# Attention scores from four 64x64 tiles, and the softmax division on GpSimd, in a two-layer hybrid encoder

## The chip, the cores and the metric

One core of a Trainium2 chip runs the whole program. The metric is device time in microseconds of one execution. Five engines run their own instruction streams and meet at semaphores: TensorE (PE; PEld is its weight load), VectorE (DVE), ScalarE (ACT), GpSimd (POOL) and SyncE (SP), which issues most of the transfers.

## The reference

The reference is one inference step of a two-layer encoder. The tokens are 16 learned meta tokens with 512 prompt frames, and 64 sample frames of another stream: 592 in all. In each layer a projection feeds three branches (attention, a short convolution, a Conformer convolution), which are gated, merged and followed by a convolutional feed-forward block. The change lies within attention:

```python
def sink_softmax(s, sink):
    m = jnp.maximum(jnp.max(s, axis=-1, keepdims=True), sink)
    e = jnp.exp(s - m)
    return e / (jnp.sum(e, axis=-1, keepdims=True) + jnp.exp(sink - m))
...
    s = jnp.einsum('nbqhgd,nbkhd->nbhgqk', qb, kb).astype(jnp.float32) * ATTN_SCALE
    s = jnp.where(valid[None, :, None, None, None, :], s, NEG_BIG)
    sink = sinks.astype(jnp.float32).reshape(N_KV_HEADS, GROUP)[None, None, :, :, None, None]
    p = sink_softmax(s, sink)
    o = jnp.einsum('nbhgqk,nbkhd->nbqhgd', p.astype(v.dtype), vb)
```

There are 16 query heads of 64 numbers in two groups of eight, each group with one head of keys and values. A chunk of 64 queries sees its own keys and those of the two chunks before.

## The kernel before

All arrays run token-minor: a tile has 128 channels on its partitions and tokens along its free axis. The long stretches of the program are panels of projection weights on TensorE (L493), which keep it busy; the attention stage of each layer lies between two such stretches, from about 202 to 278 us in layer 0 and from 1415 to 1491 us in layer 1.

The stage runs over ten chunks of queries, `n` = 0 to 9: the meta tokens' chunk, eight of the prompt, and the sample's. They have 16, 80, 144 and seven times 192 keys. Each chunk is done for both groups `v` = 0, 1, which makes 20 steps a layer. Each engine has a program of its own, whose order is written out by hand and staggered by steps:

- GpSimd, `stage`: copies the chunk's rotated queries from `X` into a block-diagonal tile at `O_QS` (L427 and L428, the two 64-row halves). The rest of that tile was set to zero once a layer (L387). `qs_done` counts the steps staged.
- TensorE, `attention`: the scores of a step (L573: four matmuls, each of 128 rows, which are the 64 numbers of two heads, by 128 columns, the 64 queries of both), then the values of the step three before (L605), then the transposes of the step two before (`turn`, L588 and L590). A matmul of plain float32 leaves two records.
- VectorE, `attention`: for chunk `n` the denominators of chunk n-1 (L1274 adds the sink's exponential to the sums, L1276 takes the reciprocal, L1279 multiplies the probabilities by it in place), the maxima of chunk n (L1252, with L1257 and L1259 for the sink), the second half of the transposed probabilities out of PSUM (`copy_rest`, L1268), and the remainder of the outputs (`outputs_lo`, L1287).
- ACT, `attention`: the outputs of the step three before out of PSUM (L887), the first half of the transposed probabilities of the step two before (`copy_first`, L879), then the sink's exponential (L865) and the four exponentials with their sums (L868).

The probabilities of a group stay in one buffer from the exponentials to the transposes, so a step of the same group can follow only when they have been turned. Semaphores `s_done`, `p_done`, `rinv_done`, `pn_done`, `t_done`, `pt1_done`, `pt2_done`, `o_done`, `oh_done` and `ol_done` count the scores, exponentials, reciprocals, divisions, transposes, their two copies, the outputs and their two parts. After the last chunk, `attention_end` weaves the last steps into parts of a gate panel (`gate_part`, L493).

Of the kernel before, what the change touches and what calls it, by code (L numbers as in the profile page):

```python
# [76 lines left out]
O_KD, O_VV, O_QS, O_P, O_PT1, O_PT2 = 0, 1440, 3488, 4512, 6048, 7072  # L77
# [98 lines left out]
def encoder(nc, weights, xt, vecs, consts, kcache, vcache, cfhist, spill, y, kp, vp, scp, cfp, ffp, ks, vs):  # L176
# [5 lines left out]
    def sem(name):  # L182
        return ctx.enter_context(nc.semaphore(name))
# [26 lines left out]
    def view(off, n):  # L210
        return scr[:, off:off + n]
# [81 lines left out]
    zero_qs = sem("zero_qs")  # L293
    qs_done = sem("qs_done")
# [70 lines left out]
    def _(pool):  # L365
# [4 lines left out]

        pool.dma_start(vs[:, 0:WINDOW - DEC_SEQ, :], vcache[:, DEC_SEQ:WINDOW, :]).then_inc(vs_out, 16)
        for l in range(DEPTH):
# [14 lines left out]
            nc.gpsimd.memset(view(O_QS, 1024), 0.0).then_inc(zero_qs, 1)  # L387
            pool.wait_ge(zero_qs, l + 1)
            plain()
# [24 lines left out]
            def stage(c, n):  # L414

                q0 = chunk_span(c)[0]
                for v in range(N_KV):
                    if isinstance(c, int) and c == 0:
                        pool.wait_ge(qrot, l * KT + (4 * (v + 1) + 2))
                    pool.wait_ge(s_done, l * 20 + n * 2 + v + 1)  # L420
                    plain()
                    dst = view(O_QS + 512 * v, 512).rearrange("p (i n) -> p i n", i=4)
                    if isinstance(q0, int):
                        src = X[:, 4 * v:4 * v + 4, q0:q0 + 64]
                    else:
                        src = X[:, 4 * v:4 * v + 4, bass.ds(q0, 64)]
                    nc.gpsimd.tensor_copy(dst[0:64, :, 0:64], src[0:64, :, :])  # L427
                    nc.gpsimd.tensor_copy(dst[64:128, :, 64:128], src[64:128, :, :]).then_inc(qs_done, 1)  # L428

            for c in range(3):  # L430
                stage(c, c)
            with pool.Fori(3, N_CHUNK) as c:
                stage(c, c)
            stage(CHUNKS - 1, CHUNKS - 1)
# [46 lines left out]
    def _(pe):  # L481
# [82 lines left out]
        def scores(l, c, n, v):  # L564
            k0, nk = chunk_span(c)[1:]
            it = l * 20 + n * 2 + v
            pe.wait_ge(qs_done, it + 1)
            pe.wait_ge(p_done, it + 1)
            nk = max(nk, 128)
            for i in range(4):  # L570
                keys = KD[:, v, k0:k0 + nk] if isinstance(k0, int) else \
                    view(O_KD, 1440)[:, bass.ds(k0 + 720 * v, nk)]
                last = nc.tensor.matmul(PS[:, 2 * v + i // 2, 256 * (i % 2):256 * (i % 2) + nk],  # L573
                                        view(O_QS + 512 * v + 128 * i, 128), keys, start=True, stop=True)
            last.then_inc(s_done, 1)

        def turn(l, c, n, v):

            nk = chunk_span(c)[2]
            n1, n2 = key_split(c)  # L580
            it = l * 20 + n * 2 + v
            pe.wait_ge(pn_done, it + 1)
            pe.wait_ge(pt1_done, it + 1)
            if n2:
                pe.wait_ge(pt2_done, it2(l, n, v) + 1)
            for i in range(4):
                P = view(O_P + 768 * v + 192 * i, 192)
                last = nc.tensor.transpose(PS[0:n1, 4, 128 * i:128 * i + 128], P[:, 0:n1], ident)  # L588
                if n2:
                    last = nc.tensor.transpose(PS[0:n2, 5, 128 * i:128 * i + 128], P[:, n1:nk], ident)  # L590
            last.then_inc(t_done, 1)

        def values(l, c, n, v):
# [7 lines left out]
            for j, (nn, o) in enumerate(((n1, O_PT1), (n2, O_PT2))):  # L601
                for r in range(2):
                    if nn:
                        probs = scr[0:nn, o + 512 * v:o + 512 * v + 512].rearrange("p (i r n) -> p i r n", i=2, r=2)[:, :, r, :]
                        last = nc.tensor.matmul(PS[64 * r:64 * r + 64, 6 + v, 0:256], VV[0:nn, vt, j, 64 * v:64 * v + 64], probs,  # L605
                                                start=(j == 0), stop=(j == (1 if n2 else 0)))
# [415 lines left out]
    def _(dve):  # L1022
# [88 lines left out]
        for l_ in range(DEPTH):  # L1111
            V.tensor_scalar(nsink[:, 8 * l_:8 * l_ + 8], col(l_, "sink", 0, 8), -1.0, None, ALU.mult).then_inc(nsink_done, 1)
        dve.wait_ge(nsink_done, DEPTH)
        for l in range(DEPTH):
# [155 lines left out]
            def denominators(n, v):  # L1270
                nk = chunk_span(n)[2]
# [3 lines left out]
                dve.wait_ge(den_done, it + 1)  # L1275
                V.reciprocal(rinv[:, v, :], sums[:, v, :]).then_inc(rinv_done, 1)  # L1276
                dve.wait_ge(rinv_done, it + 3)
                probs = view(O_P + 768 * v, 768).rearrange("p (i n) -> p i n", i=4)[:, :, 0:nk]
                V.tensor_tensor(probs, probs, rinv[:, v, :].rearrange("p (i o) -> p i o", o=1).to_broadcast([128, 4, nk]),  # L1279
                                ALU.mult).then_inc(pn_done, 1)  # L1280
# [9 lines left out]
            def attention(n):  # L1290
# [4 lines left out]
                if has(n - 1):  # L1295
                    copy_rest(n - 1, 0)
                    denominators(n - 1, 1)
# [362 lines left out]
```

## Time and profile before

| what | us |
|---|---|
| median of three runs | 2451.64 |
| lowest and highest run | 2451.43, 2455.76 |
| the profiled execution, its own time | 2451.63 |
| its span in the trace | 2450.4 |
| PE busy in the span | 2396.0 (98%) |
| DVE busy | 1652.9 (67%) |
| ACT busy | 842.4 (34%) |
| POOL busy | 109.6 (4%) |

The span runs from the first to the last instruction that the profiler recorded; the execution's own time is 1.2 us longer. Times in rows are counted from the span's start. Shares over the whole span hide the attention stage, which is about 6% of it: a stretch of its own has to be asked for. A busy PE is not PE at its peak, since the ends of matmuls are modelled. In a timeline, what stands in brackets is the idle time of the engine ahead of the instruction and what ended it.

### The profile page before, as it was taken

How to read it: one execution, taken by the hardware profiler on the slowest of the kernel's cores; microseconds unless marked ns; L12 is line 12 of the kernel's file. 1: busy time of each engine (PE TensorE's matmuls, PEld its weight loads, DVE VectorE, ACT ScalarE, POOL GpSimd, SP SyncE). 2: the span in 40 equal slices, each digit the busy share in tenths (PEclk: the TensorE clock that was granted, in tenths of full speed). 3: DMA queues.
4: the chain of work that ended last, by engine and by line, in shares of the span. 5: the costliest groups of instructions: out<-in, count | busy, mean ns of one | idle time of the engine just before them, and what ended most of it. 6: DMA issues, size and time to landing. Idle time of an engine off the chain costs nothing.

```text
span 2450.4 us, 45650 instructions
## 1 busy us (share of the span) xinstructions
PE 2396.0 (98%) x17474; PEld 2354.0 (96%) x17474; DVE 1652.9 (67%) x2472; ACT 842.4 (34%) x1602; POOL 109.6 (4%) x199
## 2 busy tenths in 40 slices
PE   6999999999999999999999999999999999999997
PEld 6997899999999999999999978999999999999996
DVE  8888888875435663645788888888754366556376
ACT  4126422223423432423431273222243244334243
POOL 0023100000000000000000231000000000000000
PEclk9999999999999999999999999999999999999998
DMA  4221122222232222222232201222222322222223
GB/s 182 86 86 37 36 84 85 79 78 78 95 98 87 78 86 78 77 86 78 88 122 79 94 19 60 77 86 77 81 83 92 102 86 78 85 78 86 78 82 105
DMA packets 57367, 204.22 MB, mean 83 GB/s; under 512 B 8142, under 2 KB 8238, under 8 KB 57006
## 3 DMA queue, kind: packets, MB, share of 16 engines
q1 hardware_dynamic: 52560, 190.03, 23.1%
q0 software_dynamic: 4704, 12.79, 1.8%
q8 instruction: 68, 1.11, 0.2%
q14 instruction: 35, 0.29, 0.0%
HBM read 193.14 MB, written 8.50 MB: 82 GB/s over the span
## 4 chain that ended last, share of the span: by engine, by line
PE 92%; DVE 4%; issue 1%; ACT 1%; DMA 0%; DVEq 0%; ACTq 0%; SPq 0%
PE ps L493 85%; PE ps L522 5%; PE ps L588 1%; DVE w_lo L1026 1%; ACT w_hi L760 1%; PE ps L573 1%; DVE scratch L1279 1%; PE ps L605 1%; PE ps L533 0%; DVE score_max L1252 0%; PE ps L590 0%; DVE scratch L1268 0%; DVE branch_lo L1287 0%; DVE scratch L1040 0%; DVE x_q_merged L1518 0%
## 5 line engine op out<-in xcount | busy, mean ns | idle before, releaser
L760 ACT ACTIVATE w_hi<-raw 128x1024 fp32r<-128x1024 f32 x348 | 368.9, 1060 | 1231.2 <-PE ps L493 1161.3
L493 PE MATMUL ps<-xn_hi,w_hi 128*128 128x296 f32 (+1 forms) x3584 | 779.1, 299 | 2.6 <-DVE w_lo L1026 2.6
L493 PE MATMUL ps<-xn_hi,w_lo 128*128 128x296 f32 (+1 forms) x3584 | 778.8, 299 | 0.0
L493 PE MATMUL ps<-xn_lo,w_hi 128*128 128x296 f32 (+1 forms) x3584 | 774.3, 297 | 0.0
L1026 DVE TENSOR_TENSOR w_lo<-raw,w_hi 128x1024 fp32r<-128x1024 f32 x350 | 428.7, 1225 | 494.1 <-ACT w_hi L760 493.0
L493 PEld LDWEIGHTS ps<-xn_hi,w_hi 128*128 128x128 f32 x3584 | 583.2, 189 | 4.3 <-DVE w_lo L1026 2.7
L493 PEld LDWEIGHTS ps<-xn_lo,w_hi 128*128 128x128 f32 x3584 | 582.8, 189 | 0.0
L493 PEld LDWEIGHTS ps<-xn_hi,w_lo 128*128 128x128 f32 x3584 | 579.8, 189 | 0.0
L493 PE MATMUL ps<-branch_hi,w_hi 128*128 128x296 f32 (+1 forms) x1296 | 282.7, 299 | 0.4
L493 PE MATMUL ps<-branch_hi,w_lo 128*128 128x296 f32 (+1 forms) x1296 | 281.6, 299 | 0.0
L493 PE MATMUL ps<-branch_lo,w_hi 128*128 128x296 f32 (+1 forms) x1296 | 279.9, 297 | 0.0
L1076 DVE SCALAR_TENSOR_TENSOR cf_acc<-glu,vec,cf_acc 128x622 f32<-128x622 f32 x352 | 279.9, 863 | 0.0
L493 PEld LDWEIGHTS ps<-branch_hi,w_hi 128*128 128x128 f32 x1296 | 211.0, 189 | 2.4 <-DVE w_lo L1026 1.8
L493 PEld LDWEIGHTS ps<-branch_lo,w_hi 128*128 128x128 f32 x1296 | 210.7, 189 | 0.0
L493 PEld LDWEIGHTS ps<-branch_hi,w_lo 128*128 128x128 f32 x1296 | 209.7, 189 | 0.0
L1463 DVE SCALAR_TENSOR_TENSOR scratch<-scratch,vec 128x594 f32<-128x594 f32 x176 | 147.3, 837 | 36.6 <-ACT scratch L987 29.9
L1509 DVE TENSOR_TENSOR x_q_merged<-x_q_merged,ps 128x592 f32 (+1 forms) x48 | 36.7, 765 | 133.4 <-PE ps L493 122.9
L987 ACT ACTIVATE scratch<-scratch,vec 128x594 f32<-128x594 f32 x88 | 69.9, 795 | 160.7 <-DVE scratch L1486 97.1
L1062 DVE SCALAR_TENSOR_TENSOR cf_acc<-glu,vec,cf_acc (+1 forms) x128 | 110.9, 867 | 16.9 <-DVE cf_acc L1062 13.6
L522 PE MATMUL ps<-xn_hi,w_hi 128*128 128x296 f32 (+1 forms) x192 | 45.7, 321 | 17.4 <-DVE w_lo L1026 11.3
L868 ACT ACTIVATE scratch<-ps,neg_max 128x192 f32<-128x192 f32 (+3 forms) x160 | 59.5, 381 | 0.0
L573 PE MATMUL ps<-scratch 128*128 128x192 f32 (+2 forms) x320 | 54.7, 314 | 3.7 <-ACT scratch L868 3.7
(160 smaller groups left out, 2173.3 us busy)
## 6 DMA issues: line engine op xcount, KB each, us to landing
raw<-in_weights SPq DMA_DIRECT2D x350, 512.0 KB, 3.2
spill<-x_q_merged POOLq DMA_DIRECT2D x2, 2368.0 KB, 9.3
x_q_merged<-spill POOLq DMA_DIRECT2D x16, 296.0 KB, 3.1
x_q_merged<-in_xt SPq DMA_DIRECT2D x4, 592.0 KB, 8.1
out_y<-x_q_merged SPq DMA_DIRECT2D x8, 296.0 KB, 2.3
scratch<-scratch POOLq DMA_DIRECT2D x64, 18.5 KB, 2.8
con<-in_consts SPq DMA_DIRECT2D x1, 592.0 KB, 11.3
vec<-in_vecs SPq DMA_DIRECT2D x1, 576.0 KB, 5.6
```

The source lines that it names most:

```text
L493: last = nc.tensor.matmul(out[:, h, :], a[:, s, wk], b[:, k, t0 + h * n:t0 + (h + 1) * n], start=(k == 0 and j == 0), stop=(k == nk - 1 an ...
L522: last = nc.tensor.matmul(outs[p][:, h, :], a[:, p, wk], b[:, k, t0 + h * n:t0 + (h + 1) * n], start=(k == 0 and j == 0), stop=(k == nk - ...
L573: last = nc.tensor.matmul(PS[:, 2 * v + i // 2, 256 * (i % 2):256 * (i % 2) + nk], view(O_QS + 512 * v + 128 * i, 128), keys, start=True, ...
L588: last = nc.tensor.transpose(PS[0:n1, 4, 128 * i:128 * i + 128], P[:, 0:n1], ident)
L760: nc.scalar.activation(wh[:, s, :], raw[:, s, :], ACT.Copy).then_inc(hi_done, 1)
L868: last = nc.scalar.activation(view(O_P + 768 * v + 192 * i, nk), PS[:, 2 * v + i // 2, 256 * (i % 2):256 * (i % 2) + nk], ACT.Exp, bias=nm ...
L987: nc.scalar.activation(dst, src[:, 0:S_OUT], ACT.Identity, bias=0.0, scale=col(l, "ffw", m * 3)) \
L1026: return V.tensor_tensor(wl[:, s, :], raw[:, s, :], f(wh[:, s, :]), ALU.subtract).then_inc(lo_done, 1)
L1062: V.scalar_tensor_tensor(tile(acc, m), src, col(l, "cfw", m * CF_K + k), tile(acc, m), ALU.mult, ALU.add).then_inc(tap_glu, 1)
L1076: V.scalar_tensor_tensor(a, tile(G, 2 * g + t, k, CF_OUT), col(l, "cfw", k + (2 * g + t) * CF_K), a, ALU.mult, ALU.add).then_inc(tap_rest[ ...
L1463: V.scalar_tensor_tensor(dst, src[:, k:k + S_OUT], col(l, "ffw", m * 3 + k), dst, ALU.mult, ALU.add) \
L1509: V.tensor_tensor(halves(kept_tile(X, m, l)), halves(kept_tile(X, m, l)), d_tile(d0 + n + j, half(l)), ALU.add) \
```

## The change

Scores: each step's four matmuls of 128x128 become eight of 64x64, straight from the rotated queries in `X`. A tile is a half of the array's rows (`r`, the head's 64 numbers, in the upper or the lower half of `X`'s partitions) and a half of its columns (`e`, the 64 queries of a head in the tile beside it). The four tiles follow each other in the order (0,0), (1,1), (0,1), (1,0), and the two row halves write to different PSUM banks. The staging tile, its memset, the copies on GpSimd and both their semaphores are gone; TensorE waits for the rotated queries itself, at the first chunk. Heads lie in another order in PSUM, so the sinks are negated in four pieces a layer, and the values read the probabilities in another pattern.

Division: the multiply by the reciprocal moves from VectorE to GpSimd, 20 a layer in a row of their own. TensorE's transposes and VectorE's next reciprocal of the group wait for it through `pn_done`. On VectorE, the second group's addition and reciprocal now stand ahead of the first group's copy.

```diff
-O_KD, O_VV, O_QS, O_P, O_PT1, O_PT2 = 0, 1440, 3488, 4512, 6048, 7072
+O_KD, O_VV, O_P, O_PT1, O_PT2 = 0, 1440, 4512, 6048, 7072
...
+        nc.gpsimd.sem_inc(pn_done, 2)
         pool.dma_start(vs[:, 0:WINDOW - DEC_SEQ, :], vcache[:, DEC_SEQ:WINDOW, :]).then_inc(vs_out, 16)
...
-            nc.gpsimd.memset(view(O_QS, 1024), 0.0).then_inc(zero_qs, 1)
-            pool.wait_ge(zero_qs, l + 1)
-            plain()
             pool.wait_ge(glu_first, l + 1)
...
-            def stage(c, n):
-
-                q0 = chunk_span(c)[0]
+            def divide(n, v):
+
+                nk = chunk_span(n)[2]
+                pool.wait_ge(rinv_done, l * 20 + n * 2 + v + 3)
+                pool.wait_ge(p_done, l * 20 + n * 2 + v + 3)
+                plain()
+                probs = view(O_P + 768 * v, 768).rearrange("p (i n) -> p i n", i=4)[:, :, 0:nk]
+                nc.gpsimd.tensor_tensor(probs, probs, rinv[:, v, :].rearrange("p (i o) -> p i o", o=1)
+                                        .to_broadcast([128, 4, nk]), ALU.mult).then_inc(pn_done, 1)
+
+            for n in range(CHUNKS):
                 for v in range(N_KV):
-                    if isinstance(c, int) and c == 0:
-                        pool.wait_ge(qrot, l * KT + (4 * (v + 1) + 2))
-                    pool.wait_ge(s_done, l * 20 + n * 2 + v + 1)
-                    plain()
-                    dst = view(O_QS + 512 * v, 512).rearrange("p (i n) -> p i n", i=4)
...
-                    nc.gpsimd.tensor_copy(dst[0:64, :, 0:64], src[0:64, :, :])
-                    nc.gpsimd.tensor_copy(dst[64:128, :, 64:128], src[64:128, :, :]).then_inc(qs_done, 1)
-
-            for c in range(3):
-                stage(c, c)
-            with pool.Fori(3, N_CHUNK) as c:
-                stage(c, c)
-            stage(CHUNKS - 1, CHUNKS - 1)
+                    divide(n, v)
...
         def scores(l, c, n, v):
-            k0, nk = chunk_span(c)[1:]
-            it = l * 20 + n * 2 + v
-            pe.wait_ge(qs_done, it + 1)
-            pe.wait_ge(p_done, it + 1)
+            q0, k0, nk = chunk_span(c)
+            if n == 0:
+                pe.wait_ge(qrot, l * KT + (4 * (v + 1) + 2))
+            pe.wait_ge(p_done, l * 20 + n * 2 + v + 1)
             nk = max(nk, 128)
-            for i in range(4):
-                keys = KD[:, v, k0:k0 + nk] if isinstance(k0, int) else \
-                    view(O_KD, 1440)[:, bass.ds(k0 + 720 * v, nk)]
-                last = nc.tensor.matmul(PS[:, 2 * v + i // 2, 256 * (i % 2):256 * (i % 2) + nk],
-                                        view(O_QS + 512 * v + 128 * i, 128), keys, start=True, stop=True)
+            for i in (0, 2):
+                for r, e in ((0, 0), (1, 1), (0, 1), (1, 0)):
+                    last = nc.tensor.matmul(PS[64 * e:64 * e + 64, 2 * v + r, 128 * i:128 * i + nk],
+                                            X[64 * r:64 * r + 64, 4 * v + i + e, q0:q0 + 64],
+                                            KD[64 * r:64 * r + 64, v, k0:k0 + nk], start=True, stop=True)
             last.then_inc(s_done, 1)
...
-            pe.wait_ge(pn_done, it + 1)
+            pe.wait_ge(pn_done, it + 3)
...
-                        probs = scr[0:nn, o + 512 * v:o + 512 * v + 512].rearrange("p (i r n) -> p i r n", i=2, r=2)[:, :, r, :]
+                        probs = scr[0:nn, o + 512 * v:o + 512 * v + 512] \
+                            .rearrange("p (h i e n) -> p i h e n", h=2, i=2, e=2)[:, :, :, r, :]
...
         for l_ in range(DEPTH):
-            V.tensor_scalar(nsink[:, 8 * l_:8 * l_ + 8], col(l_, "sink", 0, 8), -1.0, None, ALU.mult).then_inc(nsink_done, 1)
+            for e in range(2):
+                for r in range(2):
+                    there = nsink[64 * e:64 * e + 64, 8 * l_:8 * l_ + 8].rearrange("p (v h i) -> p v h i", v=2, h=2)[:, :, r, :]
+                    here = col(l_, "sink", 0, 8)[64 * r:64 * r + 64, :].rearrange("p (v i e) -> p v i e", v=2, i=2)[:, :, :, e]
+                    last = V.tensor_scalar(there, here, -1.0, None, ALU.mult)
+            last.then_inc(nsink_done, 1)
...
                 V.tensor_tensor(sums[:, v, :], sums[:, v, :], es[:, v, :], ALU.add).then_inc(den_done, 1)
                 dve.wait_ge(den_done, it + 1)
+                dve.wait_ge(pn_done, it + 1)
                 V.reciprocal(rinv[:, v, :], sums[:, v, :]).then_inc(rinv_done, 1)
-                dve.wait_ge(rinv_done, it + 3)
-                probs = view(O_P + 768 * v, 768).rearrange("p (i n) -> p i n", i=4)[:, :, 0:nk]
-                V.tensor_tensor(probs, probs, rinv[:, v, :].rearrange("p (i o) -> p i o", o=1).to_broadcast([128, 4, nk]),
-                                ALU.mult).then_inc(pn_done, 1)
...
                 if has(n - 1):
+                    denominators(n - 1, 1)
                     copy_rest(n - 1, 0)
-                    denominators(n - 1, 1)
```

TensorE, a step in the middle of the stage, before: the scores L573, the values L605 and the first transposes L588, L590.

```order
L573 MATMUL ps<-scratch 128x192 [waits p_done,qs_done]
L573 MATMUL ps<-scratch 128x192 x3
L605 MATMUL ps<-scratch 64x256 [waits ol_done,pt2_done,pt1_done]
L605 MATMUL ps<-scratch 64x256 x3
L588 MATMUL ps<-con,scratch 96x128 [waits pt2_done,pt1_done,pn_done]
L590 MATMUL ps<-con,scratch 96x128
```

The same place after (L560 scores, L594 values, L576 and L578 transposes):

```order
L560 MATMUL ps<-scratch,x_q_merged 64x192 [waits p_done]
L560 MATMUL ps<-scratch,x_q_merged 64x192 x7
L594 MATMUL ps<-scratch 64x256 [waits ol_done,pt2_done,pt1_done]
L594 MATMUL ps<-scratch 64x256 x3
L576 MATMUL ps<-con,scratch 96x128 [waits pt2_done,pt1_done,pn_done]
L578 MATMUL ps<-con,scratch 96x128
```

The order of scores, values and transposes stays; the scores have twice the matmuls and one wait less.

VectorE, a steady chunk before, from the first group's denominators to the remainder of the outputs (L1274 addition, L1276 reciprocal, L1279 multiply, L1252 to L1259 maxima, L1268 copy, L1287 outputs):

```order
L1274 TENSOR_TENSOR exp_sums<-exp_sums,sink_exp 128x4 [waits p_done]
L1276 RECIPROCAL inv_den<-exp_sums 128x4 [waits den_done]
L1279 TENSOR_TENSOR scratch<-scratch,inv_den 128x768 [waits rinv_done]
L1252 TENSOR_REDUCE score_max<-ps 128x4 [waits s_done]
L1257 SCALAR_TENSOR_TENSOR neg_max<-score_max,neg_sink 128x4 [waits p_done,mx_done]
L1259 TENSOR_TENSOR sink_diff<-neg_max,neg_sink 128x4 [waits nm_done]
L1268 COPY scratch<-ps 96x512 [waits o_done,t_done]
L1274 TENSOR_TENSOR exp_sums<-exp_sums,sink_exp 128x4 [waits p_done]
L1276 RECIPROCAL inv_den<-exp_sums 128x4 [waits den_done]
L1279 TENSOR_TENSOR scratch<-scratch,inv_den 128x768 [waits rinv_done]
L1287 TENSOR_TENSOR branch_lo<-ps,branch_hi 128x4x64 [waits oh_done]
```

The same stretch after (L1267 addition, L1270 reciprocal, L1246 to L1253 maxima, L1262 copy, L1277 outputs):

```order
L1267 TENSOR_TENSOR exp_sums<-exp_sums,sink_exp 128x4 [waits p_done]
L1270 RECIPROCAL inv_den<-exp_sums 128x4 [waits pn_done,den_done]
L1246 TENSOR_REDUCE score_max<-ps 128x4 [waits s_done]
L1251 SCALAR_TENSOR_TENSOR neg_max<-score_max,neg_sink 128x4 [waits p_done,mx_done]
L1253 TENSOR_TENSOR sink_diff<-neg_max,neg_sink 128x4 [waits nm_done]
L1267 TENSOR_TENSOR exp_sums<-exp_sums,sink_exp 128x4 [waits p_done]
L1270 RECIPROCAL inv_den<-exp_sums 128x4 [waits pn_done,den_done]
L1262 COPY scratch<-ps 96x512 [waits o_done,t_done]
L1277 TENSOR_TENSOR branch_lo<-ps,branch_hi 128x4x64 [waits oh_done]
```

Both multiplies are gone, the reciprocals wait for `pn_done`, and the second group's addition and reciprocal stand ahead of the copy that they followed.

GpSimd, the last chunk's copies and the first exports of keys before:

```order
L427 COPY scratch<-x_q_merged 64x4x64
L428 COPY scratch<-x_q_merged 64x4x64
L427 COPY scratch<-x_q_merged 64x4x64
L428 COPY scratch<-x_q_merged 64x4x64
L441 DMA out_kp<-scratch 64x128
L443 DMA out_ks<-scratch 64x128
```

The whole stage of a layer after, up to the same exports (L417 is the division):

```order
L417 TENSOR_TENSOR scratch<-scratch,inv_den 128x4x16
L417 TENSOR_TENSOR scratch<-scratch,inv_den 128x4x16 [waits rinv_done,p_done]
L417 TENSOR_TENSOR scratch<-scratch,inv_den 128x4x80 [waits rinv_done,p_done] x2
L417 TENSOR_TENSOR scratch<-scratch,inv_den 128x4x144 [waits rinv_done,p_done] x2
L417 TENSOR_TENSOR scratch<-scratch,inv_den 128x768 [waits rinv_done,p_done] x14
L429 DMA out_kp<-scratch 64x128 [waits krot,cache_in]
```

Forty copies of a layer became twenty multiplies, and the exports follow the last of them.

## Rows read from the trace of the kernel before

**Rows 1.** the page's chain that ended last: its shares of the span by engine

```profile
PE 92%; DVE 4%; issue 1%; ACT 1%; DMA 0%; DVEq 0%; ACTq 0%; SPq 0%
```

**Rows 2.** windows: stretch, length, busy us of PE, PEld, DVE, ACT, POOL; clock, DMA

```profile
202.00:278.00 76.00, 70.18 (x503) 53.69 (x503) 64.20 (x163) 54.12 (x224) 24.61 (x45) 1.00 0.06 16
1415.00:1491.00 76.00, 70.19 (x505) 53.71 (x504) 64.20 (x163) 54.11 (x224) 24.58 (x45) 1.00 0.06 16
237.02:251.49 14.47, 13.58 (x98) 10.46 (x97) 13.92 (x33) 10.66 (x44) 5.07 (x8) 1.00 0.00 1
```

**Rows 3.** timeline (start, duration, instruction): scores of group 0, chunks 2, 3, 4, 9

```profile
212.26 1.15 PE L573 MATMUL ps<-scratch 128*128 128x144 f32 x8
...
216.85 1.54 PE L573 MATMUL ps<-scratch 128*128 128x192 f32 x8
...
223.29 1.47 PE L573 MATMUL ps<-scratch 128*128 128x192 f32 x8
...
258.63 1.47 PE L573 MATMUL ps<-scratch 128*128 128x192 f32 x8
```

**Rows 4.** timeline: VectorE over one steady chunk

```profile
245.61 0.15 DVE L1274 TENSOR_TENSOR exp_sums<-exp_sums,sink_exp 128x4 f32<-128x4 f32 x1
...
245.79 0.18 DVE L1276 RECIPROCAL inv_den<-exp_sums 128x4 f32<-128x4 f32 x1
...
246.01 1.19 DVE L1279 TENSOR_TENSOR scratch<-scratch,inv_den 128x768 f32<-128x768 f32 x1
...
251.91 0.42 DVE L1287 TENSOR_TENSOR branch_lo<-ps,branch_hi 128x256 f32 x1
...
252.85 0.15 DVE L1274 TENSOR_TENSOR exp_sums<-exp_sums,sink_exp 128x4 f32<-128x4 f32 x1
```

**Rows 5.** timeline: first transpose, ACT's copy, exponentials and output copy of that chunk

```profile
247.25 0.31 PE L588 MATMUL ps<-con,scratch 128*96 128x128 f32 x1 [0.38 <-DVE scratch L1279]
...
248.45 0.59 ACT L879 ACTIVATE scratch<-ps 96x512 f32<-96x512 f32 x1 [1.05 <-PE ps L590]
...
249.03 0.41 ACT L868 ACTIVATE scratch<-ps,neg_max 128x192 f32<-128x192 f32 x1
...
250.80 0.38 ACT L887 ACTIVATE branch_hi<-ps 128x256 f32 x1
```

**Rows 6.** timeline: the same steps two chunks after the start, with fewer keys

```profile
215.17 0.36 ACT L868 ACTIVATE scratch<-ps,neg_max 128x144 f32<-128x144 f32 x1
...
216.22 0.63 PE L588 MATMUL ps<-con,scratch 128*80 128x128 f32 x4
...
216.59 0.38 ACT L887 ACTIVATE branch_hi<-ps 128x256 fp32r<-128x256 f32 x1
...
216.89 0.59 ACT L879 ACTIVATE scratch<-ps 80x512 f32<-80x512 f32 x1
217.00 0.42 DVE L1287 TENSOR_TENSOR branch_lo<-ps,branch_hi 128x256 fp32r<-128x256 f32 x1
217.34 0.15 DVE L1274 TENSOR_TENSOR exp_sums<-exp_sums,sink_exp 128x4 f32<-128x4 f32 x1
```

**Rows 7.** timeline: two of GpSimd's copies, alone and beside VectorE's multiply

```profile
218.65 0.40 POOL L427 COPY scratch<-x_q_merged 64x256 f32 x1 [1.86 <-PE ps L573]
...
246.43 1.03 POOL L428 COPY scratch<-x_q_merged 64x256 f32 x1
```

**Rows 8.** timeline: the values of one step on TensorE, and the next transpose

```profile
242.33 1.08 PE L605 MATMUL ps<-scratch 96*64 96x256 f32 x8
...
243.34 0.32 PE L588 MATMUL ps<-con,scratch 128*96 128x128 f32 x1
```

**Rows 9.** timeline: the last chunk's multiply of group 0 and its transposes

```profile
267.32 0.96 DVE L1279 TENSOR_TENSOR scratch<-scratch,inv_den 128x768 f32<-128x768 f32 x1
...
268.34 0.33 PE L588 MATMUL ps<-con,scratch 128*128 128x128 f32 x1
```

**Rows 10.** timeline: VectorE's idle time at the program's head

```profile
23.48 3.85 DVE L1044 RECIPROCAL scratch<-scratch 128x592 f32<-128x592 f32 x1 [2.01 <-ACT scratch L782]
```

More of the change, by code:

```diff
@@ L292, in encoder @@
     vt_ps = sem("vt_ps")
-    zero_qs = sem("zero_qs")
-    qs_done = sem("qs_done")
     s_done = sem("s_done")
@@ L412, in _ @@
                     partners(m % 2)
-            def stage(c, n):
-                q0 = chunk_span(c)[0]
-                for v in range(N_KV):
-                    if isinstance(c, int) and c == 0:
-                        pool.wait_ge(qrot, l * KT + (4 * (v + 1) + 2))
-                    pool.wait_ge(s_done, l * 20 + n * 2 + v + 1)
-                    plain()
-                    dst = view(O_QS + 512 * v, 512).rearrange("p (i n) -> p i n", i=4)
[L423 to L426, printed above, removed]
-                    nc.gpsimd.tensor_copy(dst[0:64, :, 0:64], src[0:64, :, :])
-                    nc.gpsimd.tensor_copy(dst[64:128, :, 64:128], src[64:128, :, :]).then_inc(qs_done, 1)
-            for c in range(3):
-                stage(c, c)
-            with pool.Fori(3, N_CHUNK) as c:
-                stage(c, c)
-            stage(CHUNKS - 1, CHUNKS - 1)
+            def divide(n, v):
[7 more added lines that the diff above has]
+            for n in range(CHUNKS):
+                for v in range(N_KV):
+                    divide(n, v)
             pool.wait_ge(krot, l * 2 + 2)
@@ L1270, in denominators @@
             def denominators(n, v):
-                nk = chunk_span(n)[2]
                 it = l * 20 + n * 2 + v
```

## The prediction, made before the changed kernel ran

> **What bounds the kernel now.** I read the chain of waits first: TensorE carries 92% of it and VectorE (DVE) 4% [rows 1]. The change touches only the attention stage, so I looked at each layer's attention stage by windows: 76 us each, and the two layers agree to 0.02 us in every engine's busy time [rows 2]. Whatever the change does, it does twice. A window of 14.47 us over two steady chunks shows VectorE busy for 13.92 us, TensorE 13.58, ACT 10.66, GpSimd (POOL) 5.07 [rows 2]. "Busy" of TensorE holds the modelled tails of matmuls; it waits there in fact, as the 0.38 us ahead of a transpose shows, released by VectorE's multiply [rows 5]. So the stage is paced by VectorE's queue. A chunk is 7.24 us, from one sink addition of group 0 (L1274, 245.61) to the next (252.85) [rows 4]. The starts of group 0's scores give the pace of the whole stage: 4.59 us from chunk 2 to 3's scores, 6.44 to the next, then 35.34 us for five chunks from 223.29 to 258.63, 7.07 each [rows 3].
>
> The profiled execution took 2451.63 us, the median of three is 2451.64: the two are the same number, and I add to it.
>
> **The change, part by part.**
>
> *VectorE loses the multiply.* Two multiplies a chunk of 0.96 to 1.19 us [rows 4, 9] leave its queue, about 2.15 us, so its own work falls to some 5.1 of 7.24 us. It no longer paces the stage. The second reciprocal ahead of the first copy moves work within that slack and costs nothing by itself; its cover is these 2 us.
>
> *GpSimd gains the multiply.* 20 a layer, on an engine that then has nothing else in this stage. The trace has no two-input operation on GpSimd, so I bound it. A copy of 64x256 takes 0.40 us [rows 7]. One that shared its time with VectorE's multiply ended at 247.46, 0.26 us after the multiply's end at 247.20 [rows 4, 7]: so I read 0.26 us of the 0.40 as streaming 256 elements and 0.14 as fixed. With two inputs read one after the other, 768 elements are 2 x 3 x 0.26 + 0.14 = **1.70 us**. From below: 3 x 0.26 + 0.14 = 0.92 us if the second input were free (VectorE itself needs 0.96). From above: six whole copies, 2.40 us. I take 1.70, since the copy is the only row of that engine on the same data, and a second input is a second read.
>
> The Trainium skill, "GPSIMD Engine Reference", section 4.1, advises against this very move: two-input elementwise work belongs on VectorE, GpSimd being about 2x slower; no row here shows it. Twice the 0.96 us of VectorE would be 1.92 us, and the sum below would come to 2458.2 us instead. Section 3.1 of the same page gives 2.6 cycles an element at 1.2 GHz, an estimate of 1.66 us ahead of any fixed cost.
>
> *The new chain.* With VectorE out of the way, the time of a chunk is a loop through five engines' hand-overs, for group 0: sink addition and reciprocal, 0.36 us (245.61 to 245.97) [rows 4]; GpSimd picks it up: between 0.05 us (VectorE's multiply ends at 247.20, TensorE starts at 247.25) and 0.26 (scores end at 218.39, copy at 218.65) [rows 3 to 5, 7], taken 0.17; the multiply X; 0.05 less overlap to the transposes, 0.02; transposes to ACT's copy 1.20 (247.25 to 248.45); copy to exponentials 0.58; exponentials to ACT's output copy 1.77 (249.03 to 250.80) [rows 5]; that copy and hand-over 0.40; VectorE's remainder and second copy, up to the next sink addition 0.94 (251.91 to 252.85) [rows 4]. Sum 5.44 + X = **7.14 us** against 7.07 now. The multiply that VectorE loses comes back, longer, on the chain.
>
> - Five steady chunks: 5 x 7.14 = 35.70 against 35.34, **+0.36**.
> - Into chunk 3 to 4 (144 keys, X = 6 x 0.26 x 0.75 + 0.14 = 1.31): 5.44 + 1.31 = 6.75 against 6.44, **+0.31**.
> - One chunk earlier (80 keys, no second copy; X = 0.79): 0.36 + 0.17 + 0.79 + 0.02 + 0.67 (transposes to copy) + 0.58 + 1.42 (exponentials to output copy) + 0.41 + 0.34 (to the sink addition) = 4.76 against 4.59, **+0.17** [rows 3, 6].
> - The end: the transposes of the last chunk's group 0 start at 268.34, right behind the multiply that starts at 267.32 [rows 9]. On GpSimd it starts some 0.13 later and takes 1.70: 269.17, **+0.83**, with only the projection panel behind it, which cannot go ahead of it in TensorE's order. Group 1's division falls under that panel.
>
> Per layer +1.67, two layers **+3.3 us: 2455.0**. Each further us of X costs 5 + 0.75 + 0.42 + 1 = 7.2 us a layer, 14.3 in all.
>
> *The scores.* 8 matmuls of 64x64 take the place of four of 128x128, with half the zeros gone. In the loop above they are beside the chain, if the four tiles run together. What the trace shows is that two column tiles do: the values' 8 records of 256 columns take 1.08 us [rows 8], where the scores' 8 records of only 192 columns, one after the other, take 1.47 [rows 3]. No row shows two row halves at once. The loop through TensorE is 0.36 + 0.17 + X + 0.02 + 0.9 (transposes) + S + 1.08 (values) + 1.20 + 0.60 = 4.33 + X + S; with four tiles together S is about half of 1.47, 0.75, and the loop 5.1 + X: below the chain. With two at a time S stays 1.4 to 1.47 and it is 5.75 + X.
>
> *Staging and memset go.* 40 copies a layer vanish; scores no longer wait for GpSimd, but in the steady state they didn't end a wait. The copies and the multiply slowed each other (1.19 for 0.96, 1.03 for 0.40) [rows 4, 7]; that is inside the 7.24, not extra. The memset of the staging tile stands far ahead of the stage, under the panels, on an engine that the page shows busy for 4%: nothing. GpSimd's queue: the exports of keys and values now stand behind the divisions; they are waited for only by the next stage's weights, tens of us later. The transposes' wait moves from VectorE's count to GpSimd's, and behind it on TensorE stand the next scores: that is the loop just priced. The sinks' eight small operations in place of two stand at the program's head, where VectorE has 2.01 us of idle time at 23.48 [rows 10]: nothing, at most 6 x 0.15 [rows 4] if that cover is gone.
>
> **The rivals.**
>
> A, slower: *GpSimd's multiply is dearer.* Speaks for it: two reads, a broadcast operand, and the page named above; against: nothing but the copy's row. From X = 1.81 the loss passes 0.2%, which is 4.9 us and about what a measurement can tell here. At twice VectorE's 0.96, 1.92 us, it is 2458.2; at 2.40 it is 2455.0 + 0.70 x 14.3 = 2465.0. Chance 0.25.
>
> B, the tiles don't do what they say: *two run at a time, or one.* Two: 7.45 a chunk, +0.31 x 5 and about 0.6 for the earlier chunks, per layer +2.2: 2459.4. One: TensorE has 2 x (2.6 + 1.0 + 0.9) = 9.0 a chunk, about +12 a layer: 2480. For it: no row has row halves side by side. Against: column tiles do it. Chance 0.13, of which one at a time 0.03. The Trainium skill, "TensorEngine Tiling (Array Packing)", Key Properties, says that changing the tiling mode drains the engine. The values, in another shape than the transposes behind them, start them after 1.01 us where four rounds would be 0.87: 0.14 for a switch, two more a step, and the TensorE loop would be 7.08: level with the chain, no loss yet.
>
> C, faster: *the second input is nearly free*, X = 0.92: loop 6.36, 2455.0 - 0.78 x 14.3 = 2443.8. Faster by over 0.2% from X below 1.13. For it: no row shows what a second read costs. Against: GpSimd's copy streams one input at 1.0 ns an element (0.26 us for 256), and VectorE needs 0.96 us for both inputs of 768. Chance 0.12.
>
> **How the numbers follow.** Forecast 0.50 (X between 1.5 and 1.8 with four tiles together): 2455.0, of which 0.42 within 0.2% and 0.08 above. A 0.25, all slower. B 0.13: 0.02 same, 0.11 slower. C 0.12: 0.10 faster, 0.02 same. So faster 0.10, same 0.46, slower 0.44. The range, 2447 to 2465, leaves out most of C (X under 1.14), the end of A (X over 2.40) and B's one at a time, together somewhat under 0.2.
>
> **What would show it.** After, the multiply's rows on GpSimd at 768 elements: 1.70 us is the forecast, 1.9 and more is A, about 0.9 is C. Scores: first to last of 16 records 0.7 to 0.9 us if four run together, 1.5 if two, 2.7 if one. VectorE should show idle time released by ACT and TensorE, busy some 10 of 14.4 us; transposes should wait for GpSimd, with gaps ahead of them near 1 us. Score starts of group 0: 35.7 us for five chunks. Last chunk's transposes start 0.8 us later than their place in the stage now. I am wrong if VectorE still has no idle time, if five chunks take under 35 or over 36.5 us, or if time outside the stage moves.

## The result, and the profile after

The changed kernel takes 2457.27 us (median of 12 runs, 2454.8 to 2459.49) against 2451.64 (12 runs, 2450.55 to 2455.76): a ratio of 1.0022, 95% interval 1.0014 to 1.003. It is slower by 5.6 us, where 3.3 were forecast. The profiled execution took 2457.21 us, its span is 2456.0. The sum came out near, but two of its parts were wrong in opposite directions, and the cause of the larger one was not in it at all.

The page's chain by engine, after; GpSimd is on it now, as forecast (against [rows 1]):

```profile
PE 92%; DVE 3%; ACT 2%; issue 2%; POOL 1%; DMA 0%; DVEq 0%; ACTq 0%; POOLq 0%; SPq 0%
```

The same windows as [rows 2], after (columns as there; the third number from the end is the granted clock):

```profile
202.00:278.00 76.00, 64.35 (x647) 40.81 (x646) 51.90 (x142) 52.60 (x223) 29.93 (x29) 0.91 0.04 13
1415.00:1491.00 76.00, 64.76 (x651) 41.62 (x651) 51.45 (x142) 51.99 (x222) 27.75 (x26) 0.91 0.05 17
237.02:251.49 14.47, 12.33 (x134) 8.06 (x133) 11.18 (x29) 10.23 (x44) 6.20 (x5) 1.00 0.00 1
```

In the steady window VectorE fell from 13.92 to 11.18 us. The surprise is the clock: 0.91 over the stage, where it was 1.00. It is not the profiled execution's alone: over their whole spans, the granted clock of all twelve executions was 0.988 to 0.991, that of the kernel before, over the 67 usual executions beside the experiments, 0.992 to 0.995. Windows at the stage's start, of the kernel before:

```profile
204.00:206.00 2.00, 1.69 (x16) 1.49 (x13) 1.82 (x5) 1.49 (x3) 0.30 (x2) 1.00 0.00 0
206.00:208.00 2.00, 0.60 (x5) 0.63 (x6) 2.00 (x6) 1.22 (x9) 0.65 (x2) 1.00 0.69 242
208.00:210.00 2.00, 1.11 (x9) 0.64 (x8) 1.79 (x11) 1.19 (x9) 0.84 (x2) 1.00 0.05 21
```

and of the kernel after:

```profile
204.00:206.00 2.00, 1.49 (x25) 1.04 (x22) 1.57 (x4) 1.75 (x3) 0.00 (x0) 1.00 0.00 0
206.00:208.00 2.00, 0.43 (x16) 0.43 (x16) 2.00 (x5) 1.23 (x9) 0.00 (x0) 1.00 0.63 199
208.00:210.00 2.00, 0.23 (x11) 0.00 (x0) 1.83 (x11) 0.94 (x8) 0.05 (x1) 0.73 0.16 64
...
212.00:222.00 10.00, 10.00 (x80) 4.81 (x75) 5.00 (x18) 7.56 (x37) 2.21 (x3) 0.50 0.01 2
222.00:224.00 2.00, 2.00 (x20) 1.08 (x13) 1.48 (x5) 1.41 (x7) 0.38 (x1) 0.85 0.01 4
```

TensorE was busy for 3.40 of these 6 us before, 2.15 after: the scores of the two steps there take 0.67 us each instead of 1.06 and 1.13, and the first transposes start at 210.34 instead of 209.42. At 208.9 us the clock fell. That is ahead of the transposes in both kernels, so what stands before the fall is the shorter scores: from 204 to 208.9 us TensorE was busy for 2.82 us before, 2.15 after. It then ran at 0.50, the lower of its two levels (1.2 of 2.4 GHz), until about 222.6 us, and in layer 1 from about 1424.1 to 1437.7. Score starts of group 0, after (against [rows 3]):

```profile
214.34 1.24 PE L560 MATMUL ps<-scratch,x_q_merged 64*64 64x144 f32 x16
...
220.79 1.56 PE L560 MATMUL ps<-scratch,x_q_merged 64*64 64x192 f32 x16
...
227.06 0.88 PE L560 MATMUL ps<-scratch,x_q_merged 64*64 64x192 f32 x16
...
261.35 0.88 PE L560 MATMUL ps<-scratch,x_q_merged 64*64 64x192 f32 x16
```

Chunk 2 to 3 took 6.45 us instead of 4.59; the five steady chunks took 34.29 instead of 35.34. The same 16 records take 1.56 us at the half clock and 0.88 at the full one.

VectorE's first additions of chunks 0, 4 and 9, and ACT's first weight split behind the stage, before:

```profile
208.69 0.15 DVE L1274 TENSOR_TENSOR exp_sums<-exp_sums,sink_exp 128x4 f32<-128x4 f32 x1
231.37 0.15 DVE L1274 TENSOR_TENSOR exp_sums<-exp_sums,sink_exp 128x4 f32<-128x4 f32 x1
266.93 0.15 DVE L1274 TENSOR_TENSOR exp_sums<-exp_sums,sink_exp 128x4 f32<-128x4 f32 x1
279.58 1.06 ACT L760 ACTIVATE w_hi<-raw 128x1024 fp32r<-128x1024 f32 x1 [3.08 <-PE ps L493]
```

and after:

```profile
208.94 0.15 DVE L1267 TENSOR_TENSOR exp_sums<-exp_sums,sink_exp 128x4 f32<-128x4 f32 x1
234.50 0.15 DVE L1267 TENSOR_TENSOR exp_sums<-exp_sums,sink_exp 128x4 f32<-128x4 f32 x1
269.00 0.15 DVE L1267 TENSOR_TENSOR exp_sums<-exp_sums,sink_exp 128x4 f32<-128x4 f32 x1
282.34 1.06 ACT L749 ACTIVATE w_hi<-raw 128x1024 fp32r<-128x1024 f32 x1 [3.08 <-PE ps L481]
```

This is the account of a layer: the first four chunks went from 22.68 to 25.56 us (+2.88), the next five from 35.56 to 34.50 (-1.06), the end from 12.65 to 13.34 (+0.69): +2.51. In layer 1 the same stretch, from split to split, is 2.10 us longer. Together that is 4.6 of the 5.6 us; the last 1.0 lies outside the attention stages (0.25 ahead of the first, 0.2 between them, the rest behind the second), within the spread of the runs.

One steady chunk after, from addition to addition of group 0 (against [rows 4, 5]):

```profile
241.45 0.15 DVE L1267 TENSOR_TENSOR exp_sums<-exp_sums,sink_exp 128x4 f32<-128x4 f32 x1
...
241.63 0.18 DVE L1270 RECIPROCAL inv_den<-exp_sums 128x4 f32<-128x4 f32 x1
...
242.02 1.47 POOL L417 TENSOR_TENSOR scratch<-scratch,inv_den 128x768 f32<-128x768 f32 x1 [3.29 <-DVE inv_den L1270]
...
242.74 0.76 DVE L1251 SCALAR_TENSOR_TENSOR neg_max<-score_max,neg_sink 128x4 f32<-128x4 f32 x1
...
243.54 0.31 PE L576 MATMUL ps<-con,scratch 128*96 128x128 f32 x1 [0.82 <-POOL scratch L417]
...
244.73 0.59 ACT L868 ACTIVATE scratch<-ps 96x512 f32<-96x512 f32 x1 [1.47 <-PE ps L578]
...
245.32 0.41 ACT L857 ACTIVATE scratch<-ps,neg_max 128x192 f32<-128x192 f32 x1
...
246.91 0.39 ACT L876 ACTIVATE branch_hi<-ps 128x256 f32 x1
...
247.46 0.42 DVE L1277 TENSOR_TENSOR branch_lo<-ps,branch_hi 128x256 f32 x1 [0.52 <-ACT branch_hi L876]
...
248.39 0.15 DVE L1267 TENSOR_TENSOR exp_sums<-exp_sums,sink_exp 128x4 f32<-128x4 f32 x1
```

It is the chain of the prediction, link by link, in 6.94 us: the transposes wait for GpSimd, VectorE for ACT. The multiply takes 1.47 us. VectorE's small operation beside it, 0.76 us instead of 0.16, ends with it (243.50 and 243.49).

### The profile page after: what moved, and what is told of

Same layout as the page of the kernel before. It is cut to its first block, busy times and chain, and to the rows that moved or that the text cites. A ratio compares the mean times of both kernels' runs of the same rounds, so it can differ in the third digit from the quotient of the medians.

```text
span 2456.0 us, 46121 instructions
## 1 busy us (share of the span) xinstructions
PE 2389.3 (97%) x17794; PEld 2331.9 (95%) x17794; DVE 1630.5 (66%) x2438; ACT 840.3 (34%) x1602; POOL 113.3 (5%) x157
## 4 chain that ended last, share of the span: by engine, by line
PE 92%; DVE 3%; ACT 2%; issue 2%; POOL 1%; DMA 0%; DVEq 0%; ACTq 0%; POOLq 0%; SPq 0%
PE ps L481 84%; PE ps L510 5%; PE ps L576 1%; POOL scratch L417 1%; PE ps L594 1%; ACT w_hi L749 1%; DVE w_lo L1015 1%; PE ps L560 1%; ACT scratch L857 1%; PE ps L521 0%; PE ps L578 0%; DVE xn_lo L1122 0%; DVE scratch L1029 0%; DVE x_q_merged L1508 0%; ACT xn_hi L799 0%
## 5 line engine op out<-in xcount | busy, mean ns | idle before, releaser
L417 POOL TENSOR_TENSOR scratch<-scratch,inv_den 128x768 f32<-128x768 f32 (+3 forms) x40 | 49.7, 1243 | 121.3 <-DVE inv_den L1270 121.3
```

The source lines that it names most:

```text
L417: nc.gpsimd.tensor_tensor(probs, probs, rinv[:, v, :].rearrange("p (i o) -> p i o", o=1) .to_broadcast([128, 4, nk]), ALU.mult).then_inc(p ...
```

## The experiments

"Repeated scores" below means that TensorE computes the same scores again, into the same place, in time in which it otherwise waits; it changes no result. Ratios are against the kernel before on the same chip. "Chunk" is the steady distance of group 0's additions in layer 0. This and the fall of the clock are read from the profiled execution; the granted clock is given for every execution, over its whole span. The runs come from several chips, on which the kernel before takes 2451.64 to 2452.88 us, so differences of medians are good to about 1 us.

| kernel | chunk, us | clock falls in the first chunks | granted clock, all executions | median, us | ratio (95% interval) |
|---|---|---|---|---|---|
| changed kernel | 6.94 | yes | 0.988 to 0.991 | 2457.27 | 1.0022 (1.0014 to 1.003) |
| e1_fill | 6.94 | for some 7 us | 0.992 to 0.995 | 2453.03 | 0.9998 (0.9988 to 1.0008) |
| e5_fill_more | 6.94 | no | 0.993 to 0.996 | 2451.61 | 0.9993 (0.9983 to 1.0003) |
| e2_tiles_only | 7.01 | yes | 0.988 to 0.991 | 2457.00 | 1.0018 (1.0008 to 1.0027) |
| e7_tiles_fill | 7.00 | no | 0.993 to 0.997 | 2451.75 | 0.9995 (0.9985 to 1.0004) |
| e3_division_only | 7.35 | yes | 0.988 to 0.995 | 2459.95 | 1.0032 (1.002 to 1.0045) |
| e11_division_fill | 7.35 | no | 0.993 to 0.996 | 2462.44 | 1.0041 (1.0027 to 1.0055) |
| e8_split_only | 6.38 | yes | 0.988 to 0.991 | 2450.17 | 0.9986 (0.9977 to 0.9996) |
| e4_split_fill | 6.38 | no | 0.994 to 0.995 | 2442.62 | 0.9952 (0.9935 to 0.9969) |
| e9_order_back | 7.62 | no | 0.993 to 0.996 | 2460.88 | 1.0040 (1.0027 to 1.0053) |
| e12_early_only | 5.92 | yes | 0.988 to 0.991 | 2444.37 | 0.9967 (0.9956 to 0.9977) |
| e10_early | 5.92 | no | 0.993 to 0.996 | 2437.24 | 0.9937 (0.992 to 0.9953) |
| e6_twice | 8.8 to 9.8 | in the steady chunks | 0.984 and 0.986 | 2498.03 | 1.0183 (1.0163 to 1.0203) |

**The clock.** The theory: the idle time of TensorE in the first chunks takes its clock down, and that is the loss. The rival: GpSimd's hand-overs slow the short chunks.

```diff
-            for i in (0, 2):
+            for i in (0, 2) * {(0, 1): 4, (1, 0): 3}.get((n, v), 1):
```

> The changed kernel with TensorE kept busy at the stage's start: the scores of step 1 (chunk 0, group 1) are computed four times over and those of step 2 (chunk 1, group 0) three times, into the same place, ahead of the count that VectorE waits for, where TensorE sat idle for 2 us each. Theory 1 (the fall of TensorE's granted clock to 0.50 over some 13 us a layer is what the change costs, and it falls because the tiled scores leave TensorE idle there): clock 1.00 through the stage, the early chunks at their old pace, steady chunks 6.95 us as in the changed kernel, time 2450 to 2451. Theory 2 (the early chunks are slow because of GpSimd's hand-overs, the clock being incidental): early chunks still 3 us a layer late, 2456 to 2458.

The clock stayed up past the old place and fell later, at about 214 us, for 7 us instead of 14; the time lies between the two theories. So more of it:

```diff
+            for i in (0, 2) * {(0, 1): 4, (1, 0): 4, (1, 1): 2, (2, 0): 2}.get((n, v), 1):
```

> As e1_fill, where the clock still fell for some 7 us a layer, with more repeated scores: steps 1 and 2 four times, steps 3 and 4 twice. If TensorE's idle time in the first chunks is what takes the clock down, it now stays at 1.00 and the time is 2449 to 2451, 6 to 8 us under the changed kernel, although TensorE computes more. If the fall is tied to the division's place and not to idle time, the clock still falls and the time stays at 2453 or above.

Windows of e5_fill_more:

```profile
202.00:278.00 76.00, 65.68 (x795) 44.48 (x794) 52.48 (x143) 52.42 (x224) 30.38 (x29) 1.00 0.07 17
...
206.00:208.00 2.00, 1.23 (x48) 0.99 (x43) 1.97 (x6) 1.23 (x9) 0.00 (x0) 1.00 0.54 172
208.00:210.00 2.00, 1.66 (x64) 1.42 (x53) 1.59 (x9) 0.82 (x7) 0.00 (x0) 1.00 0.27 98
```

With eight idle-time repeats a layer the clock is 1.00 throughout the stage and 5.7 us are gone, with chunk and division untouched. The first four chunks of layer 0 take 22.6 us, against 25.6 in the changed kernel and 22.7 in the one before, so the hand-overs to GpSimd do not make them longer. The loss also goes with the length of the fall: measured from split to split, the two stages are 2.51 and 2.10 us longer than before with 13.7 us at half clock, 1.11 and 0.69 longer with the 6.8 us of e1_fill, and 0.41 and 0.83 shorter with none. The first theory is shown; the change itself, at full clock, makes no difference that can be told from none.

**Which half of the change takes the clock down.** First the tiles alone (the staging gone, the multiply on VectorE, the old order), without and with repeated scores; then the division alone (old scores, staging kept).

```diff
-            for n in range(CHUNKS):
-                for v in range(N_KV):
-                    divide(n, v)
...
+                V.tensor_tensor(probs, probs, rinv[:, v, :].rearrange("p (i o) -> p i o", o=1).to_broadcast([128, 4, nk]),
+                                ALU.mult).then_inc(pn_done, 1)
```

> Only the tiled scores and the missing staging; the multiply stays on VectorE in the old order. Theory 1: the clock falls here too, for some 13 us a layer, and the time is 2451 to 2456, although the steady chunks shrink to about 6.95 us because VectorE's multiply meets no copies. Theory 2: no fall, no early loss, about 2448.

> e2_tiles_only with the repeated scores of e1_fill. Theory 1 (the clock is all that the tiles cost): clock 1.00, time 2447 to 2450, 7 to 10 us under e2_tiles_only and faster than the kernel before. Rival (the eight tile matmuls themselves are dearer somewhere in the stage): 2452 or more with the clock at 1.00.

```diff
+            for n in range(CHUNKS):
+                for v in range(N_KV):
+                    if n + 1 < CHUNKS:
+                        stage(n + 1, n + 1, v)
+                    divide(n, v)
```

> Only the division on GpSimd, with the reciprocals ahead of the copy; the scores are the old ones, and GpSimd stages the rotated queries for the next step ahead of each division. Theory 1: clock 1.00 through the stage; the loop through TensorE (old scores, 5.75 us and the multiply's 1.47) sets the chunk, 7.2 to 7.3 us; time 2453 to 2457. Theory 2: early chunks late by 3 us a layer with the clock at 1.00, time 2459 or more.

> e3_division_only with the scores of steps 1 to 4 computed twice over. If its first chunks were slow by the clock alone, the clock stays at 1.00 and it gains 4 to 7 us on e3_division_only: 2453 to 2456. If GpSimd's copies and divisions in one queue are what delays it, it stays at 2458 or more.

Windows of e2_tiles_only, around the clock's fall:

```profile
206.00:208.00 2.00, 0.67 (x16) 0.43 (x16) 1.88 (x9) 0.46 (x5) 0.21 (x1) 0.90 0.51 203
208.00:220.00 12.00, 11.66 (x92) 5.93 (x92) 8.12 (x28) 9.10 (x46) 3.17 (x5) 0.50 0.17 30
```

Windows of e3_division_only:

```profile
208.00:210.00 2.00, 0.79 (x7) 0.58 (x7) 1.80 (x10) 1.08 (x9) 0.33 (x2) 0.73 0.13 53
210.00:222.00 12.00, 12.00 (x49) 8.09 (x48) 4.70 (x17) 6.91 (x35) 4.83 (x11) 0.50 0.00 0
```

The same windows of e11_division_fill:

```profile
208.00:210.00 2.00, 1.47 (x12) 0.98 (x11) 1.45 (x7) 1.41 (x10) 0.97 (x3) 1.00 0.00 0
210.00:222.00 12.00, 11.55 (x84) 8.79 (x84) 6.93 (x25) 9.14 (x44) 6.13 (x13) 1.00 0.00 0
```

The tiles alone bring the whole loss, 5.2 us between e2 and e7, without any division on GpSimd. With full clock they gain little: e7's time lies between those of its two theories, and in its profiled execution the two stages are 1.1 and 1.0 us shorter than before. In the trace of before, GpSimd's staging ended two waits of TensorE's weight loads a layer, both in the first chunks (2.1 us together), and none in the steady ones.

e3 is another matter. Theory 1 expected a full clock of it and 2453 to 2457 us. Its clock fell in the profiled execution, but, by the granted clock of each, not in the usual ones: its two longest, 2469.08 (the profiled one) and 2467.11 us, show a granted clock of 0.988 and 0.989, one of 2462.12 shows 0.992, and the other four, 2459.56 to 2459.95, show 0.994 and 0.995, like the kernel before. So a fall costs it 7 to 9 us when it comes, and the loss of its median is not the clock's. What brings the fall isn't shown: it came at 208.9 us, ahead of the first transposes, after 2.94 us of work since 204, no less than before.

e11 came out as its rival said: the first chunks kept the full clock, but there was little to win back, and its clock fell at the stage's end instead, to 0.53 from 273 to 276 us. Its first four chunks still take 2.9 us a layer more than those of the kernel before; how much of that is the division, the copies in the same queue or the repeated scores isn't separated. Its steady chunk is 7.35 us, near the 5.75 + 1.47 = 7.22 of the prediction's loop through TensorE, whose links follow each other in the trace: addition 248.44, multiply 249.01, transposes 250.53, scores 251.55, values 253.04, group 1's transposes 254.06, VectorE's copy 255.18, next addition 255.78. So with the old scores the division on GpSimd, with the staging copies beside it, costs time at full clock too, and the tiles pay for that.

**What sets the steady chunk.** Group 0's multiply back on VectorE, group 1's left on GpSimd:

```diff
-                for v in range(N_KV):
+                for v in (1,):
                     divide(n, v)
...
+                if v == 0:
+                    V.tensor_tensor(probs, probs, rinv[:, v, :].rearrange("p (i o) -> p i o", o=1).to_broadcast([128, 4, nk]),
+                                    ALU.mult).then_inc(pd_done, 1)
```

> As e1_fill, but group 0's multiply back on VectorE, group 1's on GpSimd. If the steady chunk is a chain through group 0's multiply, as forecast, VectorE's 0.96 us in place of 1.47 and one hand-over fewer shorten it by 0.5 to 0.6 us: 6.4 us a chunk, 2440 to 2443. If instead VectorE's queue still paces the stage, 7.0 or more a chunk and 2450 to 2453.

> e4_split_fill without the repeated scores. If the fall of the clock needs no division on GpSimd but only the shorter scores, it falls here as in e2_tiles_only, some 12 us a layer, and the time is 2446 to 2450. If it was the late first transposes, which wait for GpSimd, the clock stays at 1.00 and the time is that of e4_split_fill, 2442.6.

The chunk fell by 0.56 us, as the chain says: 1.47 against 0.96 us, and a hand-over less. Without the repeats the clock fell in both layers and took 7.6 us, although the first transposes no longer wait for GpSimd: with e2, this shows that the shorter scores are enough for the fall. Next the order on VectorE, once back to the old and once further on:

```diff
+                    copy_rest(n - 1, 0)
                     denominators(n - 1, 1)
-                    copy_rest(n - 1, 0)
```

> As e5_fill_more, with VectorE's first copy put back ahead of the second group's addition and reciprocal. The prediction held that this order is free either way, since VectorE has 2 us of slack: 2450 to 2453. Rival: the copy now waits for transposes that wait for GpSimd, and with it the second group's reciprocal and its division start late: 7.5 us or more a chunk, 2456 to 2462.

The copy now waits for transposes that wait for GpSimd, and the second division starts after it. VectorE and GpSimd of e9_order_back:

```profile
241.36 0.31 PE L576 MATMUL ps<-con,scratch 128*96 128x128 f32 x1 [0.82 <-POOL scratch L417]
...
242.48 0.69 DVE L1262 COPY scratch<-ps 96x512 f32<-96x512 f32 x1 [0.96 <-PE ps L578]
243.09 0.15 DVE L1267 TENSOR_TENSOR exp_sums<-exp_sums,sink_exp 128x4 f32<-128x4 f32 x1
243.27 0.18 DVE L1270 RECIPROCAL inv_den<-exp_sums 128x4 f32<-128x4 f32 x1
...
243.65 1.47 POOL L417 TENSOR_TENSOR scratch<-scratch,inv_den 128x768 f32<-128x768 f32 x1 [2.35 <-DVE inv_den L1270]
```

GpSimd sat idle for 2.35 us, and the chunk is 7.62. The new order is no side issue: it is worth some 9 us (2460.88 against 2451.61). In the profiled execution the clock also fell at the end of layer 0's stage, from 271.8 to 275.2 us, and that end is 1.5 us longer than layer 1's, where it stayed up.

```diff
-                if has(n - 1):
-                    denominators(n - 1, 0)
                 if has(n):
                     maxima(n, 0)
...
                     maxima(n, 1)
+                    denominators(n, 0)
                 if has(n - 1):
+                    copy_rest(n - 1, 1)
                     outputs_lo(n - 1, 0)
-                    copy_rest(n - 1, 1)
...
             maxima(0, 1)
+            denominators(0, 0)
```

> As e5_fill_more, with group 0's addition and reciprocal moved ahead of the second copy and of the outputs' remainder on VectorE, directly behind the maxima. If the steady chunk is the chain of the prediction, with 0.55 us to the remainder and 0.93 us of remainder and copy in it, both of which this order takes out, a chunk falls by about 1.3 us, to 5.6 to 5.9, and the time to 2432 to 2439. If GpSimd, ACT or TensorE sets the chunk by itself, it stays above 6.5 us and the time above 2445.

> e10_early without the repeated scores: the changed kernel with nothing but VectorE's order altered. If the clock's fall at the stage's start is set by how little TensorE does there, whatever the later chunks cost, it falls here again for 10 to 13 us a layer and the time is 5 to 6 us above e10_early: 2442 to 2444. If the earlier reciprocal of the first chunk brings the first transposes early enough, the clock stays at 1.00 and the time is that of e10_early, 2437.

e10_early beats both kernels, with a ratio of 0.9937 to the one before. The remainder and the copy are off the chain; the chunk fell by 1.02 us, less than the 1.3 expected, since another loop now closes. TensorE and ACT of e10_early:

```profile
249.15 0.31 PE L576 MATMUL ps<-con,scratch 128*96 128x128 f32 x1
...
250.34 0.59 ACT L868 ACTIVATE scratch<-ps 96x512 f32<-96x512 f32 x1 [0.37 <-PE ps L578]
...
251.14 1.08 PE L594 MATMUL ps<-scratch 96*64 96x256 f32 x8
...
252.16 0.31 PE L576 MATMUL ps<-con,scratch 128*96 128x128 f32 x1
```

Transposes, ACT's copy, values, and the next transposes: 3.01 us here, 5.92 for two steps. The transposes now start 1.02 us behind the values ahead of them on TensorE, as in [rows 8]: the division has left the chain. Without repeats (e12) the clock falls as in the changed kernel, for 7 us of time.

**The price of the multiply.**

```diff
+                twin = view(3488, 768).rearrange("p (i n) -> p i n", i=4)[:, :, 0:nk]
+                nc.gpsimd.tensor_tensor(twin, probs, rinv[:, v, :].rearrange("p (i o) -> p i o", o=1)
+                                        .to_broadcast([128, 4, nk]), ALU.mult).then_inc(tw_done, 1)
+                pool.wait_ge(tw_done, l * 20 + n * 2 + v + 1)
```

> As e5_fill_more, with every division on GpSimd done twice, the first into a place that nothing reads, so X grows from 1.47 to about 3.1 us. If the chain through the multiply sets the chunk, all of the 1.6 us shows: 8.5 to 8.9 us a chunk, and by the sum's 7.2 us a layer for each us of X the time is 2472 to 2482. If something else sets it (VectorE's or ACT's queue), a chunk stays under 8 us and the time under 2465.

2498.03 us, from two runs: the multiply is on the chain, but the rise is 46 us, not the 22 of 14.3 us for each us of X. GpSimd, VectorE and TensorE of e6_twice:

```profile
240.65 1.47 POOL L422 TENSOR_TENSOR scratch<-scratch,inv_den 128x768 f32<-128x768 f32 x1
240.72 1.42 DVE L1272 TENSOR_TENSOR exp_sums<-exp_sums,sink_exp 128x4 f32<-128x4 f32 x1
242.17 0.18 DVE L1275 RECIPROCAL inv_den<-exp_sums 128x4 f32<-128x4 f32 x1
242.17 0.31 PE L581 MATMUL ps<-con,scratch 128*96 128x128 f32 x1 [2.37 <-POOL scratch L422]
...
242.55 1.47 POOL L419 TENSOR_TENSOR scratch<-scratch,inv_den 128x768 f32<-128x768 f32 x1 [0.44 <-DVE inv_den L1275]
```

VectorE's addition of group 1 took 1.42 us instead of 0.15, up to the end of group 0's multiply. So group 1's division can't start before, and the two divisions of a chunk go one after the other, with VectorE's steps between. TensorE waits longer, and its clock falls again and again (0.83 on average from 230 to 260 us). How much of the 46 us is the one and how much the other is not separated.

## Why the prediction came out, point by point

- **VectorE no longer sets the pace:** right. 11.18 of 14.47 us busy, with idle time released by ACT and TensorE; some 10 were forecast, and 1.2 are the small operation that is held beside group 0's multiply, 0.60 us a chunk. Its addition, reciprocal, remainder and copy stay links of the chain, as forecast.
- **The multiply's size:** mis-sized, 1.70 us forecast, 1.47 measured; 1.15 at 144 keys, 0.72 at 80. From 320 to 768 elements it grows by 0.75 us, 1.67 ns an element, where the copy's row doubled gave 2.03: two reads cost less than two passes of a copy. The Trainium skill's "GPSIMD Engine Reference", section 4.1, names about 2x VectorE's time for operations of two inputs; here it is 1.47 against 0.96, 1.5x. The measurement decides.
- **The chain:** right in every link, 6.94 against 7.14 us; the multiply is 0.23 shorter, exponentials to output copy 1.59 for 1.77, the hand-over to VectorE 0.55 for 0.40. Five chunks: -1.06 us where +0.36 was forecast. By the starts of group 0's scores they took 34.29 us, under the 35 that the prediction named as a sign of being wrong; the links stand, but a chunk is 0.20 us shorter than forecast, and two of the five, at 6.73 us, 0.41.
- **The end:** right, +0.69 a layer for +0.83.
- **The tiles:** four run together: 16 records in 0.88 us, the forecast being 0.7 to 0.9. Rival B is out.
- **The order on VectorE:** the prediction held it free, covered by slack. Keeping it makes the steps right, but the reason was wrong: put back, it costs some 9 us, because the copy would stand in a queue behind GpSimd.
- **The first chunks:** this step failed. The sum gave them +0.48 us a layer, at full clock, and nothing to the step from chunk 0 to 1; they took +2.88 in layer 0, and -0.04 and -0.47 in the two layers of e5_fill_more, at full clock. The prediction said of the scores only that they were "beside the chain", and of TensorE's idle time nothing. But the windows of before show 0.60 and 1.11 us busy in 2 at the stage's start, two of the three least of the stage, and the change shortens just that work.
- **The total:** 2455.0 forecast, 2457.27 measured, inside the range. Time outside the stages, another sign that the prediction named, moved by 1.0 us in this pair of executions, within the spread of the runs. Without the clock's fall the same steps end at 2451.61. So the loss was forecast for a reason, the dearer multiply, that isn't its cause; the cause was in no rival, and that the number lies so near is luck.

## What to carry to other kernels

Work that is shortened off the chain can cost when the engine is TensorE: look at the stretches where it is least busy before and after the change, and at the granted clock there, before calling an edit free. When a step moves to another engine, go through every queue that waits for it and put ahead of that wait what doesn't need it; here two such moves on VectorE's queue were worth some 9 and 14 us, more than the change itself.

## What the runs showed of the hardware

- TensorE's granted clock fell to 0.50 at 208.9 us, after 2.15 us of work since 204 us (2.82 in the kernel before, whose clock stayed up), and stayed there for 13.7 us, though the engine was busy for 10.00 of the 10 us from 212 to 222. The same matmuls then take 1.56 us for 0.88. The amount of work alone doesn't tell: in e3_division_only the clock fell at the same place after 2.94 us.
- A GpSimd multiply of two inputs holds VectorE's small operations with two inputs in SBUF: 0.76 us for 0.16 in the changed kernel, 1.42 for 0.15 in e6_twice, each ending within 0.02 us of the multiply's end; the maxima out of PSUM, in the same stretch, took 0.94 to 0.96 as before. The Trainium skill's "SBUF — State Buffer", section "Who interferes with whom", states that the ports these two engines share are an exclusive lock, and that a VectorE instruction with two inputs in SBUF contends with a GpSimd instruction that reads SBUF. These rows agree, and show it held to the end of the multiply.
- Four 64x64 tiles of plain float32, on two row halves and two column halves, run side by side: 16 records of 192 columns in 0.88 us, where 8 records of 128x128 took 1.47.
